# Weight tiles in transfers of four instead of two

## The diff under test

Tiles 12 to 171 come as 40 transfers of four tiles, 4 MB with 32 KB a partition, into three slots of four tiles; such a slot is fetched again once all four of its tiles were used. Tiles 0 to 11 and 172 to 193 still come in pairs, now as halves of a row of the stream, which is stored four tiles to a row. Large transfers have semaphores of their own, and the waits of TensorE choose between the two kinds. The 96 KB that the ring takes of each partition stay as they were.

```diff
--- before.py
+++ after.py
@@ -66,6 +66,25 @@
     _n += _tiles
 N_TILES = _n
 RING = 12
+QUAD = 4
+N_QUADS = -(-N_TILES // QUAD)
+
+FIRST_QUAD, LAST_QUAD = RING, N_TILES // QUAD * QUAD - 5 * QUAD
+QUAD_SLOTS = RING // QUAD
+
+
+def in_quad(n):
+    return FIRST_QUAD <= n < LAST_QUAD
+
+
+def pairs_before(n):
+
+    return sum(not in_quad(m) for m in range(n % RING, n, RING))
+
+
+def quads_before(n):
+    return sum(in_quad(m) for m in range(n % RING, n, RING))
+
 
 
 PER = 4
@@ -220,8 +239,8 @@
         DIAGS = 3
         diag = [at(f"diag{d}", [P, PER, T], o + (38 + d) * KB) for d in range(DIAGS)]
         o += 51 * KB + 512
-        slot_pair = [at(f"slot_pair{s}", [P, 2 * TILE], o + 16 * KB * s) for s in range(RING // 2)]
-        slot = [slot_pair[s // 2][:, s % 2 * TILE:(s % 2 + 1) * TILE] for s in range(RING)]
+        slot_quad = [at(f"slot_quad{s}", [P, QUAD * TILE], o + 32 * KB * s) for s in range(QUAD_SLOTS)]
+        slot = [slot_quad[s // QUAD][:, s % QUAD * TILE:(s % QUAD + 1) * TILE] for s in range(RING)]
         homes = [home_xr, home_mod, home_xn2, home_last, home_h2t, home_keys, home_query]
         down_row = homes + [slot[s] for s in LEFT[:4]]
         up_row = [slot[s] for s in LEFT[4:]]
@@ -263,6 +282,7 @@
         pool_w_landed, keys_landed = sem("pool_w_landed"), sem("keys_landed")
         x_taken, x1_loaded = sem("x_taken"), sem("x1_loaded")
         pair_landed = [sem(f"pair_landed{s}") for s in range(RING // 2)]
+        quad_landed = [sem(f"quad_landed{s}") for s in range(QUAD_SLOTS)]
         tile_used = sem("tile_used")
         c_sig_ready, cond_ready = sem("c_sig_ready"), sem("cond_ready")
         ss1_ready, root1_ready, xn_ready = sem("ss1_ready"), sem("root1_ready"), sem("xn_ready")
@@ -314,10 +334,17 @@
             def _(sp):
                 def tiles(a, b):
                     for n in range(a, b, 2):
-                        if n >= RING:
-                            sp.wait_ge(tile_used, n - RING + 2)
-                        sp.dma_start(slot_pair[n % RING // 2][:, :], stream[n // 2])\
-                          .then_inc(pair_landed[n % RING // 2], 16)
+                        quad, at_tile = n % RING // QUAD, n % QUAD
+                        if in_quad(n) and at_tile == 0:
+                            sp.wait_ge(tile_used, n - RING + QUAD)
+                            sp.dma_start(slot_quad[quad][:, :], stream[n // QUAD])\
+                              .then_inc(quad_landed[quad], 16)
+                        elif not in_quad(n):
+                            if n >= RING:
+                                sp.wait_ge(tile_used, n - RING + 2)
+                            cols = slice(at_tile * TILE, (at_tile + 2) * TILE)
+                            sp.dma_start(slot_quad[quad][:, cols], stream[n // QUAD][:, cols])\
+                              .then_inc(pair_landed[n % RING // 2], 16)
 
                 sp.dma_start(vec[:, :], vec_in).then_inc(vec_landed, 16)
                 tiles(0, 2)
@@ -374,12 +401,17 @@
 
             @block.tensor
             def _(pe):
+                def tile_landed(n):
+                    if in_quad(n):
+                        return quad_landed[n % RING // QUAD], 16 * (quads_before(n) + 1)
+                    return pair_landed[n % RING // 2], 16 * (pairs_before(n) + 1)
+
                 def product(name, b, lhs, t0=0, t1=None, opened=False):
 
                     count = COUNT[name]
                     for t in range(t0, count if t1 is None else t1):
                         n = FIRST[name] + t
-                        pe.wait_ge(pair_landed[n % RING // 2], 16 * (n // RING + 1))
+                        pe.wait_ge(*tile_landed(n))
                         w = slot[n % RING].rearrange("p (c h n) -> p c h n", c=2, h=2)
                         for c in range(2):
                             cc = 2 * t + c
@@ -1095,7 +1127,7 @@
             "out": (w_out[0], 0), "query": (w_query[0], 0)}
     for n, name in enumerate(("shift1", "scale1", "gate1", "shift2", "scale2", "gate2")):
         wide[name] = (ada, n * D)
-    stream = np.empty((N_TILES, P, TILE), f32)
+    stream = np.zeros((QUAD * N_QUADS, P, TILE), f32)
     for name, _ in GROUPS:
         part = stream[FIRST[name]:END[name]]
         if name == "kv":
@@ -1109,8 +1141,8 @@
             w, off = wide[base]
             part[:] = pair_tiles(w, off + int(g) * HALF, off + int(g) * HALF + BANK)
 
-    stream = np.ascontiguousarray(stream.reshape(N_TILES // 2, 2, P, TILE).transpose(0, 2, 1, 3)
-                                  .reshape(N_TILES // 2, P, 2 * TILE))
+    stream = np.ascontiguousarray(stream.reshape(N_QUADS, QUAD, P, TILE).transpose(0, 2, 1, 3)
+                                  .reshape(N_QUADS, P, QUAD * TILE))
 
     bias = b_ada[0].reshape(6, D)
     vec = np.zeros((CORES, P, VEC_W), f32)
```

## The program it belongs to

```python
mod = silu(c) @ w_ada + b_ada            # 2048 x 12288: shift1, scale1, gate1, shift2, scale2, gate2
h = rms_norm(x, g1) * (1 + scale1) + shift1
z = h @ w_in                             # q, k, v, pool channels, two gates
y_attn = chunk_window_attention(q, k, v, sinks)
y_pool = linear_per_group(trailing_means(p_in) - p_in) * pool_scale
merged = sigmoid(ga) * (y_attn @ w_branch_attn) + sigmoid(gp) * (y_pool @ w_branch_pool)
x = x + gate1 * (merged @ w_out)
h2 = rms_norm(x, g2) * (1 + scale2) + shift2
q = h2 @ w_query                         # 8 heads choose 16 of 16384 experts each
x = x + gate2 * sum(gelu(h2 . down[expert]) * weight * up[expert])
```

## The kernel as it stood

| what | value |
|---|---|
| time, median of 3 runs | 853.29 us (850.72 to 856.03) |
| profiled execution: its own time | 852.61 us |
| its span on the slowest core | 850.8 us |
| TensorE matmuls busy | 655.6 us, 77% |
| VectorE busy | 230.6 us, 27% |
| chain that ended last, DMA's share | 71%, of it the stream's pairs 50% |
| hardware queue of the transfers | 14992 packets, 207.63 MB |
| software queue of the gathers | 18432 packets, 67.92 MB |

### One profiled run, no edit

The page is one execution under the profiler, slowest core; times in us unless marked ns, Lnnn a source line. Parts: engine busy times, 40 slices in busy tenths (PEclk is TensorE's granted clock), DMA queues, the critical chain, the costliest instruction groups (busy, mean ns, idle before and its releaser), DMA issues.

```text
span 850.8 us, 5768 instructions; the slowest of 8 cores (841.6 to 850.8 us)
## 1 busy us (share of the span) xinstructions
PE 655.6 (77%) x2328; PEld 215.5 (25%) x2328; DVE 230.6 (27%) x409; ACT 62.2 (7%) x155; POOL 127.0 (15%) x132
## 2 busy tenths in 40 slices
PE   2877789899997778787877877879674669684786
PEld 0222234344432222222222222223121123221221
DVE  1000010103000000000010000037648669867585
ACT  0110010011200000010000000001001110010100
POOL 0000000000000000000000000001335456765431
PEclk9787778888888777787767787787766767776898
DMA  8999999999999999999999999999999999999963
GB/s 266 329 322 332 332 338 337 341 337 338 337 335 340 334 342 338 340 343 336 344 336 344 340 338 344 336 344 334 341 333 335 316 325 291 330 329 316 341 234 105
DMA packets 33450, 275.91 MB, mean 324 GB/s; under 512 B 11818, under 2 KB 12074, under 8 KB 12338
## 3 DMA queue, kind: packets, MB, share of 16 engines
q1 hardware_dynamic: 14992, 207.63, 72.4%
q0 software_dynamic: 18432, 67.92, 24.1%
HBM read 341.32 MB, written 0.52 MB: 402 GB/s over the span
## 4 chain that ended last, share of the span: by engine, by line
DMA 71%; PE 20%; issue 3%; DVE 3%; POOL 1%; SPq 0%; ACT 0%; POOLq 0%; DVEq 0%
DMA slot_pair<-stream 50%; DMA slot_pair<-up,up_rows 12%; PE bank L387 11%; PE bank L648 4%; DMA home_last<-down,expert 4%; PE bank L462 4%; DMA home_keys<-down,expert 2%; DMA slot_pair<-down,expert 2%; POOL slot_pair L370 1%; DVE products_b L1044 1%; PE h_rows L497 0%; SPq L319 0%; PE h_rows L484 0%; POOL slot_pair L356 0%; DVE x L1069 0%
## 5 line engine op out<-in xcount | busy, mean ns | idle before, releaser
L387 PE MATMUL bank<-slot_pair,cond_rep 128*64 128x512 f32 x768 | 233.3, 763 | 83.2 <-DMA slot_pair<-stream 83.2
L648 PE MATMUL bank<-slot_pair,diag 128*64 128x512 f32 x480 | 141.2, 752 | 63.4 <-DMA slot_pair<-up,up_rows 63.4
L387 PE MATMUL bank<-slot_pair,h_t 128*64 128x512 f32 x448 | 124.6, 716 | 17.3 <-DMA slot_pair<-stream 16.1
L387 PEld LDWEIGHTS bank<-slot_pair,cond_rep 128*64 128x64 f32 x768 | 63.2, 167 | 245.2 <-issue 141.3
L356 POOL DMA_INDIRECT home_xr<-down,expert x6 | 6.1, 1011 | 586.5 <-DVE expert L1018 584.4
L648 PEld LDWEIGHTS bank<-slot_pair,diag 128*64 128x64 f32 x480 | 45.3, 168 | 158.6 <-issue 152.5
L370 POOL DMA_INDIRECT slot_pair<-up,up_rows x64 | 63.2, 988 | 95.3 <-PE bank L648 48.6
L387 PEld LDWEIGHTS bank<-slot_pair,h_t 128*64 128x64 f32 x448 | 36.5, 158 | 99.7 <-issue 77.3
L827 DVE TENSOR_TENSOR small<-h_rows,vec 128x8 f32<-128x8 f32 x8 | 1.0, 165 | 174.5 <-PE h_rows L406 174.5
L387 PE MATMUL bank<-slot_pair,m_t 128*64 128x512 f32 x128 | 39.4, 773 | 10.2 <-DMA slot_pair<-stream 9.4
L462 PE MATMUL bank<-slot_pair,h_t 128*128 128x512 f32 x64 | 33.9, 701 | 2.5 <-DMA slot_pair<-stream 2.5
(11 more groups left out here) (179 smaller groups left out, 360.0 us busy)
## 6 DMA issues: line engine op xcount, KB each, us to landing
slot_pair<-stream SPq DMA_DIRECT2D x97, 2048.0 KB, 32.4
xr<-x_rows SPq DMA_DIRECT2D x1, 1024.0 KB, 14.7
pool_wt<-pool_w SPq DMA_DIRECT2D x1, 1024.0 KB, 36.8
keys<-keys_t SPq DMA_DIRECT2D x1, 1024.0 KB, 33.8
slot_pair<-up,up_rows POOLq DMA_INDIRECT x64, 20.6
vec<-vec_in SPq DMA_DIRECT2D x1, 488.5 KB, 5.8
slot_pair<-down,expert POOLq DMA_INDIRECT x22, 25.8
out<-x SPq DMA_DIRECT2D x1, 256.0 KB, 2.1
```

What stands on the lines that cost most here:

```text
L387: mm = pe.matmul(bank[b][h * T:(h + 1) * T, :], lhs(cc), w[:, c, h, :], start=(cc == 0 and not opened), stop=(cc == 2 * count - 1))
L648: mm = pe.matmul(bank[g][h * T:(h + 1) * T, :], lhs, rows[:, h * BANK:(h + 1) * BANK], start=first, stop=last)
```

## Measured

Slower: a run takes 1.0% more time than it did.

The changed kernel takes 859.68 us, median of 7 runs (858.88 to 863.39), against 852.88 for the kernel before: a ratio of 1.0101, 95% interval 1.0081 to 1.0121. It is slower by about 1%, where 849 us had been forecast. The ratios here come from the executions in the chip's faster state and differ a little from the quotients of the medians, which for the change is 1.0080. The profiled execution took 863.39 us, 3.7 more than the median, so ends of single executions are read with that much room; its span is 861.3 us on the slowest core.

The account below looks back on a forecast made before the run. The prediction took the DMA transfers themselves to bound the kernel where the change acts. 853.3 us less 5 for longer rows plus 1 for the queue at the pool product gave about 849 us, range 839 to 859.

Parts of the forecast that it names:

- The transfers themselves are the bound.: From 200 to 500 us DMA engines are always busy at 337 to 341 GB/s; only faster-moving bytes can cut the time.
- Longer rows save a fixed cost per packet: In the 40 large transfers, rows twice as long and half the completions save 2 to 8 us, about 5.
- The rate while all engines are busy: For the 40 large transfers, 167.8 MB were counted at 339 GB/s, about 495 us, before any gain from longer rows.
- The queue at the pool product: At the pool product, slots asked for after four tiles leave about 2.5 us to spare; 1 us was charged.
- The way to the other side: Row length changes nothing; queue dry some 4 us at pool product, later waits: about 864 us; over 1% slower 0.18.

## Afterwards

### Why the prediction was wrong

The main cause of the slower time is how the change lays the stream out in memory, read by large transfers. A row of the stream starts 32 KB behind the one ahead, where in the kernel before it was 16 KB. Read this way packets take longer though every engine is busy: 797 ns per 16 KB against 781 between 100 and 150 us, 810 against 778 between 200 and 250, 791 against 774 between 250 and 350. By 350 us the stream is 7.1 us of transfer behind, and the last tiles land 4.3 us later (641.6 against 637.3 us, mean of the cores). With nothing changed but 512 unused bytes behind each row, the same 40 large transfers under the same waits were 2.0 us of transfer behind by 350 us and took 853.41 us, a ratio of 1.0027 (1.0007 to 1.0047) where the change had 1.0101 (1.0081 to 1.0121).

It takes the layout together with the rest of the change. The layout alone, with pairs and the waits of before, took 853.72 us (1.0009, 0.9994 to 1.0024), and the waits by fours alone 853.28 us (1.001, 0.9982 to 1.0039). Large transfers can also lose time without this layout: made of two 16 KB rows a partition, from a stream laid out as before, they took 861.12 us (1.0076, 1.0042 to 1.0110), with quick packets (776 ns per 16 KB from 250 to 350 us) but engines that finish far apart.

The Trainium skill, page "DMA: Bandwidth & Descriptors", section "Latency and other measured facts", lists copies of rows in HBM, the chip's main memory, that slow down as the pitch from row to row grows over large powers of two, from 207 GB/s at 512 KiB to 103 at 4 MiB; 4 KiB more of pitch brought 214 back there, and 192 bytes did not. It infers, and calls it not verified, that streams in lock step meet in the same channels of that memory. This case agrees in kind at a much smaller pitch, 32 KB, where 512 bytes more took the loss from 1.01% to 0.27%. What in the memory the engines meet at, no run here shows.

The steps one by one:

- "The transfers themselves are the bound." Right: the engines are busy for 99 to 100% of the time up to 600 us in both kernels, and what moved was the rate.
- Longer rows save a fixed cost per packet, 2 to 8 us in all, about 5. This is the step that failed first. It was taken from gathers of 8 KB rows at 328 GB/s and pairs of 16 KB rows at 339, as if all of the difference were such a cost. The packets themselves say otherwise: the quickest (5th percentile) took 309 ns for 8 KB, 611 for 16 KB and 1,213 for 32 KB, so in the quickest packets the fixed cost is 7 to 9 ns each. The mean packet of the stream took 770 to 810 ns per 16 KB, far over the 611, so most of what could be saved is not a fixed cost. That the rest is a limit that all engines and cores share is argued, not shown. The gain was at most 9 ns in 1,550, by estimate 2.9 us of 495, and none was seen in the rate: with 512 bytes between rows it was 339 to 340 GB/s from 350 to 600 us, as in the kernel before. The Trainium skill, page "HBM Reference", section "Specifications (TRN2)", puts a core's share of the memory at about 358 GB/s; the 338 to 341 GB/s of both kernels stand just under that, and well under the 429 that 16 engines at 611 ns per 16 KB would move, by estimate.
- The rate while all engines are busy was taken as given. This is the step that cost the sign: the change also moved where the rows lie, and the rate fell to 320 to 333 GB/s up to 350 us, 7.1 us of transfer. The prediction had no term for the layout.
- The queue at the pool product would keep some 2.5 us to spare, with 1 us charged. The size was about right: on the slowest core the tightest transfer was asked for 2.9 us before the one ahead had landed, and a core's engines were idle for 0.55 us on average between 200 and 250 us. It is not what made the time. A kernel with the waits by fours and nothing else ran dry more deeply (engines busy 83% of 200 to 220 us on its slowest core) and took 853.28 us, a ratio of 1.001 (0.9982 to 1.0039).
- The way to the other side, a queue that runs dry at several waits and ends at 864 us, named the right direction and a time 4 us off, by a mechanism that alone costs nothing measurable. Nor is the pool product the one place that matters: with large transfers only behind it 0.4% of loss stayed (1.0043, 1.0021 to 1.0065).

How the low rate lasts is open. With the layout alone the stream lost 2 us of transfer by 200 us and then none; the 16 engines had drifted apart by then (4.8 us between the first and the last to finish a transfer, over tiles 56 to 71), where in the changed kernel they stayed within 2.7 us and the low rate went on to 350 us. But engines in step are not enough: with layout and waits as in the change and each 4 MB asked for as two transfers of 2 MB, they stayed as close (2.7 us there), and packets took 772 ns per 16 KB between 250 and 350 us. Nor are they needed: with large transfers only behind the pool product the engines were 5.9 us apart over tiles 72 to 87, and packets took 784 ns, against 774 in the kernel before. Of the kernels with every engine busy, low rates behind 250 us were seen only with 4 MB transfers of unbroken 32 KB rows that start 32 KB apart. The kernel with two 2 MB transfers took 855.60 us, a ratio of 1.0051 (1.0027 to 1.0076), and this half per cent is not assigned. Nor are the 0.27% that remain with 512 bytes between rows: in the profiled execution of that kernel the last tiles landed 2.0 us earlier than in the kernel before.

Behind the stream the delay goes on to the end. The first choice of experts is ready 8.4 us later (595.3 against 586.9 us, mean of the cores), partly because two tiles of the query product now wait for their large transfer. That part alone does no harm: with the waits by fours and nothing else it was 3.5 us later (590.4 us) at the same time. The second choice is 4.8 us later, close to the 4.3 us of the last tiles, and the spans end 7.6 us later on average in the profiled executions. The 2.8 us between the second choice and the end are not assigned.

### What to carry to other kernels

Transfers of 2 MB already filled the queue here; larger ones gained nothing, and the change of layout that went with them cost. Read GB/s where the engines are fully busy, and when it falls, move the row starts by a little: it is a cheap test. A queue that runs dry for a few microseconds is not proof of a loss; see whether the bytes are still behind 100 us later.

### What the runs showed of the hardware that was not expected

- 512 bytes between rows of 32 KB, read by 16 engines on 8 cores, were worth 0.7% of the kernel (a ratio of 1.0027 against 1.0101).
- The 16 engines drift apart over a long stream: from 4.9 us between the first and the last of a transfer at tiles 24 to 39 to 9.9 us at tiles 116 to 171 in the kernel before. A transfer lands with the last, so drift costs latency: at tile 110 the change is 7.1 us of transfer behind and lands 4.5 us later, as its engines finish closer together.
- One transfer of 4 MB made of two 16 KB rows a partition drew the engines apart more than two transfers of 2 MB under the same waits (the last 7.2 us behind the mean against 3.8 over tiles 40 to 55), and took 861.12 us against 853.28.
